# Own rows' weights: low parts of eight halves moved from GpSimd to the vector engine, with its subtractions spread between residual steps

**Trace summary.** How to read it: one execution, slowest core, us unless ns; L and a number is a source line. 1 busy time by engine, 2 the same in 40 slices (tenths; PEclk the granted TensorE clock), 3 DMA queues, 4 the chain that set the end, 5 groups by cost and what they waited for, 6 DMA issues and landing times.

```text
span 1211.1 us, 14520 instructions; the slowest of 8 cores (1205.2 to 1211.1 us)
## 1 busy us (share of the span) xinstructions
PE 1140.3 (94%) x5900; PEld 931.2 (77%) x5900; DVE 682.5 (56%) x910; ACT 533.7 (44%) x751; POOL 280.6 (23%) x130
## 2 busy tenths in 40 slices
PE   6967999999999999999999998999999999788998
PEld 1356888888888888888878887887778777566786
DVE  1655865295637763576673555544423326766877
ACT  2440544343433443354621345353424437666774
POOL 0203412241223221331213354000010220661110
PEclk9887999999999999999999999999999999899899
DMA  9996401431132212240243344503121229968793
GB/s 267 249 143 202 108 23 45 160 93 34 35 140 74 87 35 105 70 126 18 82 143 105 91 125 146 204 1 122 35 105 70 70 87 302 333 233 261 249 340 140
DMA packets 30770, 159.21 MB, mean 131 GB/s; under 512 B 4968, under 2 KB 5096, under 8 KB 19056
## 3 DMA queue, kind: packets, MB, share of 16 engines
q1 hardware_dynamic: 24656, 130.36, 34.7%
q10 hardware_dynamic: 6048, 27.92, 7.4%
HBM read 148.79 MB, written 4.23 MB: 126 GB/s over the span
## 4 chain that ended last, share of the span: by engine, by line
PE 73%; DVE 11%; DMA 10%; ACT 3%; issue 2%; POOL 1%; SPq 1%; ACTq 0%; DVEq 0%
PE ps L2233 11%; PE ps L2235 10%; PE ps L2234 10%; DMA raw<-in_w_stream_dram 4%; DMA ada<-in_w_ada_dram 4%; PE ps L2513 3%; DVE act L2055 3%; PE ps L2248 3%; PE ps L2250 3%; PE ps L2252 3%; PE ps L2490 3%; PE ps L2890 2%; PE ps L2670 2%; PE ps L2672 2%; PE ps L2671 2%; DMA act<-in_own_halves_dram 2%
## 5 line engine op out<-in xcount | busy, mean ns | idle before, releaser
L2233 PE MATMUL ps<-act_hi,w_hi 128*128 128x512 f32 x480 | 191.6, 399 | 18.8 <-POOL w_lo L584 18.1
L2235 PE MATMUL ps<-act_hi,w_lo 128*128 128x512 f32 x480 | 188.5, 393 | 0.0
L2234 PE MATMUL ps<-act_lo,w_hi 128*128 128x512 f32 x480 | 188.1, 392 | 0.0
L582 POOL CAST w_hi<-raw 128x1024 fp32r<-128x1024 f32 x39 | 43.8, 1122 | 436.3 <-PE ps L2235 154.0
L2233 PEld LDWEIGHTS ps<-act_hi,w_hi 128*128 128x128 f32 x480 | 90.7, 189 | 36.5 <-POOL w_lo L584 18.5
L2235 PEld LDWEIGHTS ps<-act_hi,w_lo 128*128 128x128 f32 x480 | 90.6, 189 | 20.4
L2234 PEld LDWEIGHTS ps<-act_lo,w_hi 128*128 128x128 f32 x480 | 90.8, 189 | 16.2
L584 POOL TENSOR_TENSOR w_lo<-raw,w_hi 128x1024 fp32r<-128x1024 f32 x39 | 99.3, 2546 | 3.1
L863 ACT ACTIVATE pt_hi<-ps 128x640 fp32r<-128x640 f32 (+1 forms) x64 | 43.5, 680 | 123.8 <-PE ps L2490 123.8
L1727 DVE TENSOR_TENSOR pt_lo<-ps,pt_hi 128x640 fp32r<-128x640 f32 (+1 forms) x64 | 50.5, 789 | 82.0 <-ACT pt_hi L863 81.9
L637 POOL TENSOR_TENSOR bias<-bias,mask 128x1024 f32<-128x1024 f32 x8 | 19.0, 2386 | 217.9 <-DMA mask<-in_mask_t_dram 139.7
(11 more groups left out here) (474 smaller groups left out, 2723.4 us busy)
## 6 DMA issues: line engine op xcount, KB each, us to landing
act<-in_own_halves_dram SPq DMA_DIRECT2D x54, 1024.0 KB, 9.1
raw<-in_w_stream_dram SPq DMA_DIRECT2D x56, 512.0 KB, 3.8
ada<-in_w_ada_dram SPq DMA_DIRECT2D x4, 2048.0 KB, 29.0
rope_sb<-in_rope_dram ACTq DMA_DIRECT2D x4, 1024.0 KB, 5.1
stage<-in_x_t_dram ACTq DMA_DIRECT2D x8, 512.0 KB, 4.5
wa<-in_kv_halves_dram SPq DMA_DIRECT2D x4, 1024.0 KB, 9.1
qw<-in_q_halves_dram SPq DMA_DIRECT2D x4, 1024.0 KB, 6.7
wb<-in_kv_halves_dram SPq DMA_DIRECT2D x4, 1024.0 KB, 7.4
```

Of the source, the lines that this page charges most:

```text
L2233: nc.tensor.matmul(out, wh, xh, start=start, stop=False, skip_group_check=onto)
L2234: nc.tensor.matmul(out, wh, xl, start=False, stop=False, skip_group_check=onto)
L2235: return nc.tensor.matmul(out, wl, xh, start=False, stop=stop, skip_group_check=onto)
```

**Starting point.**

- time, median of 3 runs: 1212.86 us (1212.2 to 1213.34)
- profiled execution, own time: 1212.92 us
- its span, slowest core: 1211.1 us (cores 1205.2 to 1211.1)
- TensorE matmul busy: 1140.3 us, 94%
- vector engine busy: 682.5 us, 56%
- ScalarE busy: 533.7 us, 44%
- GpSimd busy: 280.6 us, 23%
- L2055, subtractions on the vector engine, the 14 in the group of the page: 46.8 us, 3353 ns each

**Computes.**

```python
def second_block(x, mem, ...):
    for l in range(DEPTH):
        x = x + _hybrid_mixer(_rmsnorm(x, g_mix[l]), w_in[l], ..., w_diff_out[l], w_fox_out[l], w_o[l], lambda_init)
        x = x + _memory_cross_attention(_rmsnorm(x, g_mem_q[l]), _rmsnorm(mem, g_mem_kv[l]),
                                        w_q_mem[l], w_kv_mem[l], w_o_mem[l])
        x = x + _sq_relu_mlp(_rmsnorm(x, g_mlp[l]), w1[l], w2[l])
    return _rmsnorm(x, g_final)

# the end of _hybrid_mixer
    merged = jax.nn.sigmoid(ga) * (ya @ w_diff_out) + jax.nn.sigmoid(gb) * (yb @ w_fox_out)
    return merged @ w_o
```

**Patch.**

`low_by_pool` is now false for all halves before 24, so the vector engine makes the low parts of the halves 9, 11, 13, 15, 17, 19, 21 and 23 as well; GpSimd keeps 31, 39 and 47. The order of the vector engine's program changes too: 12 comes after the first merged part, 13 after the second, 16 and 17 each between the addition of a part of x2 and its low part, 25 and 26 likewise at x3. The calls `lows(19, 20)`, `lows(21, 22)` and `lows(23, 24)` stand as before, but each now has two subtractions in place of one.

```diff
         def low_by_pool(i):
-            return (i > ROUND and i % 2 == 1) if i < MLP_AT[0] else i % 8 == 7 and i < N_OWN - 1
+            return i >= MLP_AT[0] and i % 8 == 7 and i < N_OWN - 1
...
             low_of(yb_low, yb_high, blocks(bank(0), 4), "yb", 1)
-            lows(9, 12)
+            lows(9, 11)
...
             merged(0)
+            lows(12)
             low_of(part(merged_low, 0), part(merged_high, 0), blocks(bank(0), 4), "merged", 1)
             merged(1)
+            lows(13)
             low_of(part(merged_low, 1), part(merged_high, 1), blocks(bank(1), 4), "merged", 2)
-            lows(13, 16)
+            lows(14, 15)
...
             added(x2, 6, x_own, 0, WO_AT + 3)
+            lows(16)
             gained_low(x2_low, x2_high, 0, V_MEMQ, "x2")
             added(x2, 7, x_own, 1, WO_AT + 4)
+            lows(17)
             gained_low(x2_low, x2_high, 1, V_MEMQ, "x2")
             own_sum(1)
-            lows(17, 18)
+            lows(18)
             own_inverse(1)
...
             added(x3, 6, x2, 0, WOM_AT + 3)
+            lows(25)
             gained_low(x3_low, x3_high, 0, V_MLPG, "x3")
             added(x3, 7, x2, 1, WOM_AT + 4)
+            lows(26)
             gained_low(x3_low, x3_high, 1, V_MLPG, "x3")
             own_sum(2)
-            lows(25, 28)
+            lows(27, 28)
             own_inverse(2)
             lows(29, 30)
```

**Effect.** The kernel now needs 1.0% less time.

The changed kernel takes 1200.4 us (median of 4 runs, 1199.2 to 1201.2), 12.4 us less than the kernel before beside it (1212.9 us); the ratio is 0.9897, 95% interval 0.9878 to 0.9916. The slowest core's span fell from 1211.1 to 1198.3 us. Every median in this text leaves out executions in which a whole die fell behind at a lower clock. A core is paced in part by the clock that its TensorE is granted.

A forecast was written before the change was run, and what follows sets the result against it. TensorE was taken to set the pace from 1005 to 1130 us, stopped by late vector hand-overs. Gains of 7.3, 2.7 and 3.9 us, less 3 to 4 given back, made about 10.5: 1202.5 us, range 1197.5 to 1208.5.

The forecast's parts named there:

- GpSimd slows the vector engine: At the merged rows, a 128x512 vector addition took 3.24 us beside a GpSimd subtraction, 0.69 without; the engines seem to share memory access.
- half 12's subtraction had to leave its place before the merged rows: Vector engine's program: this subtraction waited for weights; with it no longer in front, merged rows come about 7 us earlier.
- the low parts of halves 25 to 28 come in time: Low parts of weights: halves 25 and 28 get theirs in time, as part of a 3.9 us gain.
- 7.3 at the merged rows: TensorE's wait where the vector engine hands over the merged rows late; 7.3 us counted as gained.
- 2.7 at x2: TensorE's wait for x2; its additions should come free at once, 2.7 us counted as gained.
- 3.9 at low parts: TensorE's wait for low parts of weights from the vector engine; 3.9 us counted as gained.
- transfers that TensorE catches up with: Weight transfers, on which ScalarE already waits: part of an estimated 3 to 4 us given back.
- The feared pairs before the memory queries: Pairs 19 and 20, 21 and 22 stand before memory queries and logits: part of 3 to 4 us given back.
- the lead would carry to the end: The end, paced by ring transfers that start as halves are used, should shift along with the gain of about 10.5 us.
- The way to the other side: 18 us more vector work delays memory attention and x3 hand-overs about 2 us at seven places, giving 1217 us; slower: 0.05.

**Why the prediction was right, and which terms were mis-sized.**

**The outcome.** 1202.5 us was forecast and 1200.4 measured, a gain of 12.4 us where about 10.5 was counted. The main cause is that the vector engine hands the rows of its own 128 tokens, and the low parts of their weights, to TensorE earlier: between 1025 us and the second turn (transposition) of hidden rows the same 368 matmuls take 90.7 us in place of 103.0, with 9.1 us less waiting and 3.2 us less at a lowered clock.

**That GpSimd slows the vector engine** was read from one addition of the merged rows, 3.24 us against 0.69. It held, and the runs give its form. That addition ended 0.55 us after a GpSimd subtraction that began at 1041.12 and took 4.50; with eight idle GpSimd subtractions added to the changed kernel, vector subtractions of 2.28 us took 6.1 and 6.6 us and ended 2.15 us after GpSimd's. It is a lock for the length of an instruction and not a slower rate. The Trainium skill says so in "SBUF — State Buffer", section "Who interferes with whom": a vector instruction with two SBUF inputs contends with a GpSimd one that reads SBUF, one with at most one SBUF input (and outside the two-port modes) doesn't, and whichever came first blocks the other. The traces here agree: an addition with an input in PSUM took 0.68 us in the middle of GpSimd's work. Those eight idle subtractions alone made the changed kernel slower than the kernel before (ratio 1.0079, 1.0049 to 1.0109). The lock also fits the busy time: 18 us of subtractions more on the vector engine raised it by only 8.7 us.

**That half 12's subtraction had to leave its place before the merged rows** was right, but the order alone would have done little there while GpSimd still works. With the new order and the old division of work the wait at the first merged part fell to 0.6 us, and half 12's subtraction, 6.65 us long under GpSimd's, then cost 6.0 us at the second part. With the division alone, and the old order, the wait at the merged rows fell to 2.4 us, that at x2 stayed (2.4), and that for low parts of weights rose from 3.9 to 5.3. In mean span of cores at equal clock the gains over the kernel before were 5.6 us (division alone), 4.9 (order alone) and, on another chip, 12.8 (both).

**That the low parts of halves 25 to 28 come in time** was right, and it is the order's work alone. From x3's second part to the hidden rows every core takes 20.3 to 20.4 us in every kernel with halves 25 and 26 between the steps of x3, also where GpSimd keeps its odd halves, and 24.7 us in every kernel with the old order there. With only these two halves put back, 3.9 us of waits for low parts came back. About 2 us of the 4.4 reached the last matmul in that comparison, and the median times of whole kernels, 1201.1 us both, don't show it.

**The sum was off in two terms, to opposite sides.** The prediction added three waits, 7.3 at the merged rows, 2.7 at x2 and 3.9 at low parts, and took off 3 to 4 us for transfers that TensorE catches up with and for pairs of subtractions ahead of the memory queries. The stage's waits fell by 9.1 us in all. Against those three terms, 13.9, that makes some 5 us given back: 1.9 and 0.8 us are new waits for ScalarE behind high parts (one of which waited 1.59 us for its weights) and 0.7 us is another at the memory attention, 1.5 us remain of the waits at the merged rows and x2, and the waits for hidden rows grew from 2.0 to 3.6 us on this core (on five of the eight they were 3.4 before, too). The feared pairs before the memory queries cost nothing: that wait went down, 2.0 to 0.6 us. So the waits brought 1.4 us less than the 10.5 forecast. The other term was missing: the clock. Behind the stop of 7.3 us in the kernel before, TensorE's granted clock was 0.53 for 4 us, near the lower of its two levels, and four matmuls took 2.06 us in place of 1.07. Over the stage it was 0.93 before the change and 0.98 after it, and the same matmuls were busy 84.5 and 81.3 us. These 3.2 us more than made up for the 1.4, and are why the gain came out above the forecast and not below it. That the two errors partly cancel is luck.

**That the lead would carry to the end** held: 12.3 us at the second turn of hidden rows, 12.8 in the span, although from 1130 to 1170 us the DMA engines have no gap left (busy share 0.99 to 1.01, 314 to 344 GB/s).

**The way to the other side,** more vector work delaying the short hand-overs of memory attention and x3, didn't come: no wait for the vector engine there is over 0.6 us.

**What to carry to other kernels.**

Before work is given to GpSimd to relieve the vector engine, look at what the vector engine runs meanwhile. If both its inputs are in SBUF it stands still for the rest of GpSimd's instruction, here up to 4.4 us (6.65 in place of 2.28) on a chain where TensorE waits. An instruction that isn't urgent belongs behind the one whose result another engine waits for, but test the order and the contention together, for one alone may only move the wait to the next hand-over. And when a long stop of TensorE goes, count the clock of what follows it as well.

**What the runs showed of the hardware that was not expected.**

- The blocking goes both ways. GpSimd's subtraction took 4.5 to 4.6 us at best and 6.2 us on average for two in a row (12.36 us) while vector subtractions ran.
- On the two chips of the experiments the granted clock went with the kernel. Of all core spans there, 0.981 or more was granted to 23% and 11% of those of the kernel before (one figure for each chip), 20% of those with the new order alone and 2% with GpSimd's eight idle subtractions, but to 77% of the changed kernel's, 90% with the new division of work alone, and 75% and 100% with halves 25 and 26 put back. In the traces the longest wait of TensorE's in this stage is 3.9 to 8.6 us, by core, in the first group (the kernel before was traced on the first chip only) and 3.0 us at most in the second. At a granted 0.81 four matmuls of 128x512 took 1.22 us in place of 1.07. Whether the stops cause it, and why the first chip showed none of it, was not tested.
